# Columns of two blocks ahead of rows, small tables and two big weights in the first stage of an encoder block

## The edit

SyncE requests all 16 columns of the first two blocks first, the small tables after the eighth of them, then the rows of the first four tiles. In the loop, the next columns come from the fifth round on. GpSimd requests `wkall` when six columns have been converted (eight before) and `wvall` when twelve have been (right behind `wkall` before). VectorE converts all 16 columns ahead of the first group of angles (8 before).

```diff
@@ pool_p1
             if t is wkall:
-                pool.wait_ge("xg", 7)
+                pool.wait_ge("xg", 5)
+            if t is wvall:
+                pool.wait_ge("xg", 11)
             p.dma_start(out=t[:].rearrange("p a b -> p (a b)"), in_=d_).then_inc(*C.inc(n, "in", 16))
@@ sp_p1
-        for k in range(8):
+        for k in range(16):
             columns(k)
-            if k == 2:
+            if k == 7:
                 sp_setup_next(sp)
-            if k % 2 == 1:
-                rows(k // 2)
+        for t in range(4):
+            rows(t)
         sp_setup_late(sp)
         for i in range(60):
             rows(i + 4)
-            columns(8 + 2 * i)
-            columns(9 + 2 * i)
+            if i >= 4:
+                columns(8 + 2 * i)
+                columns(9 + 2 * i)
@@ dve_p1
-        for k in range(8):
+        for k in range(16):
             xg_part(k)
         dve_angles(dve, 0)
         for i in range(72):
             b, r = i // 4, i % 4
             if i < 64:
                 latents(i)
-            if i < 60:
+            if 4 <= i < 60:
                 xg_part(8 + 2 * i)
                 xg_part(9 + 2 * i)
```

## The program it belongs to

```python
h = rms_norm(x, g_mix)
proj = h @ w_in
c_q, c_kv, k_rope, q_r, k_r, v_r, g_r, gate_logits = jnp.split(proj, split_idx, axis=-1)
o_a = mla_attention(c_q, c_kv, k_rope, positions, ...)
y_a = o_a.astype(x.dtype) @ w_mla_out
...
ret = bidirectional_retention(q_r, k_r, v_r, ret_decay_fwd, ret_decay_bwd)
...
y_b = o_b @ w_ret_out
merged = gates[..., :D] * y_a + gates[..., D:] * y_b
x = x + merged @ w_out
...
x = x + (jax.nn.silu(gate) * up) @ w_down
```

## Where the time went without the edit

| | before |
|---|---|
| time, median of 3 runs | 2598.79 us |
| the profiled execution's time | 2597.82 us |
| its span (slowest core) | 2596.2 us |
| spans of the 8 cores | 2583.0 to 2596.2 us |
| TensorE (PE) busy | 2340.8 us (90%) |
| ScalarE (ACT) busy | 1500.2 us (58%) |
| VectorE (DVE) busy | 1124.6 us (43%) |
| TensorE busy from 36 to 55 us | 0.00 us |

### One profiled run, no edit

The page is one execution under the profiler, slowest core; times in us unless marked ns, Lnnn a source line. Parts: engine busy times, 40 slices in busy tenths (PEclk is TensorE's granted clock), DMA queues, the critical chain, the costliest instruction groups (busy, mean ns, idle before and its releaser), DMA issues.

```text
span 2596.2 us, 36707 instructions; the slowest of 8 cores (2583.0 to 2596.2 us)
## 1 busy us (share of the span) xinstructions
PE 2340.8 (90%) x11834; PEld 1047.7 (40%) x11834; DVE 1124.6 (43%) x1655; ACT 1500.2 (58%) x2191; POOL 359.0 (14%) x428
## 2 busy tenths in 40 slices
PE   1687888969999999999999999888899889999998
PEld 0344444424344333433443334444444334444443
DVE  2676776764233423332333214566333352222323
ACT  1665665549999999999999982455222221011010
POOL 0121230300000000000000005567200001011110
PEclk7798998979999999999999999999899989999999
DMA  8444534122011101010101210000521424243536
GB/s 193 131 147 146 163 131 163 55 66 66 17 45 26 59 17 59 17 53 19 52 23 35 49 29 5 17 1 16 84 41 16 78 69 41 29 45 31 48 35 148
DMA packets 126328, 160.11 MB, mean 62 GB/s; under 512 B 76592, under 2 KB 79168, under 8 KB 125248
## 3 DMA queue, kind: packets, MB, share of 16 engines
q1 hardware_dynamic: 52864, 120.74, 15.2%
q0 software_dynamic: 73280, 37.03, 11.7%
HBM read 185.58 MB, written 8.66 MB: 75 GB/s over the span
## 4 chain that ended last, share of the span: by engine, by line
PE 65%; DVE 12%; ACT 7%; issue 6%; DMA 5%; POOL 5%; DVEq 0%; SPq 0%; ACTq 0%; POOLq 0%
PE psum L82 35%; PE psum L1018 14%; PE psum L1006 13%; ACT pt L1029 4%; DMA xs<-xT 3%; DVE rec L1069 2%; DMA yT<-f 2%; POOL gS L1174 1%; PE psum L990 1%; POOL rr L1220 1%; POOL OBt L1225 1%; POOL Qr L1181 1%; DVE y L1480 1%; DVE rr L1483 1%; DVE Kh L1043 1%
## 5 line engine op out<-in xcount | busy, mean ns | idle before, releaser
L1029 ACT ACTIVATE pt<-psum 128x1024 bf16<-128x1024 f32 x1024 | 951.4, 1140 | 53.3 <-PE psum L1006 44.0
L1018 PE MATMUL psum<-pt,Vp 128*128 128x512 bf16 x2048 | 611.4, 379 | 0.6 <-ACT pt L1029 0.6
L1006 PE MATMUL psum<-OA,Kh 96*128 96x512 bf16 x1024 | 307.4, 381 | 14.2 <-DVE Kh L1043 10.8
L1006 PE MATMUL psum<-QTodd,Kh 96*128 96x512 bf16 x1024 | 305.5, 379 | 5.8 <-DVE Kh L1043 5.4
L1018 PEld LDWEIGHTS psum<-pt,Vp 128*128 128x128 bf16 x2048 | 164.8, 97 | 298.3 <-issue 204.1
L1739 ACT ACTIVATE f<-psum 128x512 f32<-128x512 f32 x88 | 52.5, 597 | 350.9 <-PE psum L82 350.9
L1069 DVE RECIPROCAL rec<-psum 64x512 f32<-64x512 f32 x32 | 107.4, 3355 | 268.6 <-PE psum L1018 268.4
L1043 DVE SCALAR_TENSOR_TENSOR Kh<-psum,gg,rkb 64x1024 bf16<-64x1024 f32 x64 | 81.6, 1276 | 310.9 <-PE psum L990 310.4
L82 PE MATMUL psum<-x1n,wgu 128*128 128x512 bf16 x960 | 209.6, 380 | 0.0
L82 PE MATMUL psum<-wvall,xgb 128*128 128x512 bf16 x768 | 178.5, 382 | 0.5 <-DVE qr L848 0.2
L1752 DVE TENSOR_TENSOR actT<-psum,f 128x512 bf16<-128x512 f32 x88 | 60.9, 692 | 237.9 <-PE psum L82 237.9
(11 more groups left out here) (242 smaller groups left out, 3000.0 us busy)
## 6 DMA issues: line engine op xcount, KB each, us to landing
xs<-xT SPq DMA_DIRECT2D x192, 256.0 KB, 4.0
xr<-xR SPq DMA_DIRECT2D x64, 512.0 KB, 4.5
rkb<-rkd SPq DMA_DIRECT2D x64, 384.0 KB, 3.5
yT<-f SPq DMA_DIRECT2D x32, 256.0 KB, 4.2
wgu<-wgu POOLq DMA_DIRECT2D x30, 256.0 KB, 6.6
w<-w POOLq DMA_DIRECT2D x8, 512.0 KB, 9.1
wgu_c<-wgu POOLq DMA_DIRECT2D x14, 256.0 KB, 7.3
wdn<-wdown POOLq DMA_DIRECT2D x16, 224.0 KB, 6.1
```

The costliest lines, as they stand in the source:

```text
L1006: m = pe.e.matmul(pair3(e)[:, i * 512:(i + 1) * 512], lhsT=Kh2[h % 2][:, kt * 128:(kt + 1) * 128], rhs=QT(h)[0:96, qb * TB:(qb + 1) * TB], ...
L1018: m = pe.e.matmul(po3(u), lhsT=Vp[:, kt, (h % 2) * 64:(h % 2) * 64 + 128], rhs=pt3[n % 3][:, i * 512:(i + 1) * 512], start=(kt == 0), stop ...
L1029: a.activation(out=pt3[n % 3][:], in_=pair3(("s", n))[:], func=AF.Exp).then_inc(*C.inc("exp", n))
```

## Timing with the edit

Change in run time: +0.46%.

| | before | after |
|---|---|---|
| time, median of 7 runs each | 2600.82 us | 2612.77 us |
| ratio, 95% interval | | 1.0046 [1.0034, 1.0058] |
| profiled execution's time | 2597.82 us | 2612.77 us |
| its span (slowest core) | 2596.2 us | 2611.2 us |
| spans of the 8 cores | 2583.0 to 2596.2 us | 2599.8 to 2611.2 us |

The kernel became slower by about 12 us. The page of after shows hardly anything of the loss: VectorE is busy for 1125.2 us (1124.6 before) and ScalarE for 1499.4 us (1500.2 before), so neither has more work, and the 12 us are waiting. They arise in the first 100 us.

A forecast was written before the change was run, and what follows sets the result against it. It took transfers, then VectorE's and ScalarE's order, to set the pace in the first 90 us. 1.8 us at the first latent and 1.2 us of conversions made about 3 us won: 2595 us, from 2586 to 2603 us.

The forecast's parts named there:

- The step that failed: Before the decays' set-up: the first latent ends near 55.5 us, where the set-up began at 57.28 us; 1.8 us won.
- one sum of bytes: Before the first latent: 10.3 MB of columns, weights and rows must land, at 196 GB/s 53 us, about 54.5 with start and sums.
- The sentence for the other side: First columns and rows: 2 MB weight starves columns 12 to 15, rows land near 62 us; about 2603 us, no separate chance.
- The six conversions taken out of the chain: VectorE behind the set-up: six conversions of 0.49 us leave, 2.9 us, of which 1.2 us count because ScalarE is later.
- the rest of the kernel shifts by what the first stage gains or loses: Everything behind the first stage: it shifts by the sum won there, about 3 us.

## Review

### Why the prediction was wrong

In these first 100 us VectorE converts the columns for TensorE, makes the angles and the decays, and takes up each tile's latents, a product of TensorE, once ScalarE has made the norm factor of the rows; it goes through this in a fixed order.

The main cause of the measured 12 us is what VectorE now has to do and to wait for between the last column and the decays' set-up, which begins 12.2 us later than before (68.0 against 55.8 us; means of 8 cores here and below, where no core is named). The columns are not late in this: the 16th is converted at 55.7 us, and before it was the tenth that was converted at 55.8 us. The 12.2 us have two parts:

- 5.9 us are the first angles and the first latent. Before, VectorE made them (from 27.4 and 32.3 us) during its wait for the ninth column, so they cost nothing. In the change all 16 columns stand ahead of them in VectorE's order, and the angles begin at 56.0 us.
- 6.4 us are a wait of the first latent for the norm factor (12.46 us on the slowest core, 5.0 to 6.1 us on the others), since the rows are requested last.

From the decays on, 0.9 us is won back, so the first key scale, VectorE's first step that needs the norm factor of the second block, begins 11.3 us late, the attention's first exponential 12.1 us, and the time is 12.0 us longer.

The first part is shown by two runs. With 16 columns requested and converted ahead of the first angles, and the first rows, the tables and the big weights requested as before, the first latent waits for no norm factor; still the kernel took 1.0027 [1.0017, 1.0037] of before, and the first key scale began 7.8 us late. With the same requests, and the first angles, the first latent and the decays' set-up ahead of the ninth column on VectorE, it took 0.9981 [0.9953, 1.0009], and the key scale began at 84.4 us (85.3 us before). Of the 8.8 us between these two runs 2.8 us are the decays' set-up, which in the kernel before stood behind the tenth column and not in the wait. The second part is read from the trace of the change: with the rows' requests put back the wait was gone, but the kernel still took 1.0048 [1.0031, 1.0065] of before, and on the latest cores another wait stood in its place: the 16th column was converted only at 65.4 us.

The step that failed is the forecast that the first latent ends near 55.5 us, where the set-up had begun at 57.28 us, so that 1.8 us are won. It compared one sum of bytes with the old start. On the slowest core the first latent began at 71.81 us and the set-up at 72.50 us. The step went wrong in three ways.

- It let the first latent follow the last byte, and no more. It did not count that the first angles, some 5 us of VectorE from 54.39 to 59.3 us on the slowest core, and the latent had been done inside the old wait and now stand behind the new one. With the rows put back, so that no norm factor is waited for, the first latent still came at 61.2 us as a mean.
- It let 10.3 MB move at 196 GB/s from the start. On the slowest core of after the DMA engines moved 148 GB/s in the first 20 us and 7 GB/s from 20 to 27 us, while SyncE issued the tables (it requested the ninth column only at 25.61 us); from 28 to 36 us they moved 187 GB/s and from 36 to 55 us 176 GB/s. With the tables requested behind the third column the hole was gone (179 GB/s from 20 to 25 us), but the 16th column came only 1.3 us earlier.
- It took four rows for one transfer. The rows have two buffers: the first pair, requested behind 16 columns and caught with the 2 MB weight, gave its sums from 61.59 us, and only then could the second pair be requested, summed from 68.03 us. The first latent began at 71.81 us on that core, 67.4 us as a mean.

The sentence for the other side named a part of that mechanism (the weight starves the last columns, the rows, two in flight, land near 62 us) but priced it at 2603 us: 62 us is about the first pair's time on the slowest core, and the second pair's and the first angles' are missing.

Right were two things. The six conversions taken out of the chain were counted as 1.2 us of 2.9, because ScalarE is the later one there; from the decays' start to the first key scale the means are 29.5 us before and 28.6 us after, so 0.9 us. And that the rest of the kernel shifts by what the first stage gains or loses: 11.3 us at the key scale are 12.0 us in the time.

How much of the 12 us each part of the change would give back by itself is not split further. Putting back the rows alone gave 1.0048 [1.0031, 1.0065], the weights alone 1.0036 [1.0020, 1.0052], against 1.0046 for the whole change: no clear gain from either, since the waits replace each other. With the rows put back and the set-up ahead of the ninth column, but tables and weights as changed, seven of eight executions took 2601.8 to 2605.5 us and one 2630.0 us, against 2608.0 to 2616.2 us with the rows put back alone. So by the times the order on VectorE is worth several us there too; by the first key scale, 92.3 against 91.6 us, it isn't, and that stays open. What is left there begins with the small tables: requested behind the eighth column, they let VectorE wait 7.9 us (mean of four cores) for the tokens' positions before the first angles, and all that follows is late. This is read from the trace, and no run puts the tables back in that kernel.

Why a weight can hold columns at all is seen in the packets. Before, from 46 to 48 us, 19 packets of GpSimd's queue moved 0.31 MB and 18 of SyncE's 0.03 MB: about one for one, with the weight's packets some ten times as large. In each other stretch of 2 us from 36 to 54 us the two counts are also within three of each other. The queues of the kernel before from 46 to 48 us (packets, MB, share of 16 engines):

```profile
q0 software_dynamic: 19, 0.31, 88.8%
q1 hardware_dynamic: 18, 0.03, 5.7%
```

The Trainium skill, DMA: Bandwidth & Descriptors, section Queues, rings and completion order, says that an engine takes turns between the queues that have work, packet by packet. By that rule SyncE's queue, with the columns, gets a tenth of the weight's bytes from 46 to 48 us; the trace agrees, with 18 packets against 19.

### What to carry to other kernels

Before moving loads and their conversions ahead on an in-order engine, list what that engine does today inside the wait for them: work that was free there is paid for in full once it stands behind the wait. Then follow each transfer to the instruction that needs it first, with the depth of its ring, since four loads behind a two-buffer ring were two round trips here, and not bytes over bandwidth. And read the marks on all cores: putting the rows back brought four of the eight cores forward by 9 to 17 us at the first key scale, and left the kernel's time as it was, because the time is that of the slowest core.

### What the runs showed of the hardware that was not expected

- With little else in flight, the small tables hardly moved. In after, from 20 to 26 us, 366 packets carried 0.05 MB, and the ninth column, requested behind them on the same queue at 25.61 us, took 10.5 us to land, with the 1 MB weight moving beside it by then; before, with rows and columns in flight, 1799 packets with tables among them carried 1.14 MB from 12 to 18 us. Why the packets came so slowly is not shown.
- A weight requested by GpSimd had its first packets late: in after, requested at 41.19 us, none moved before 45 us; requested at 18.98 us, the first two moved between 24 and 26 us, in the hole of the tables. Before, with both requested from 28.21 us on, none moved before 32 us.
